# Fourteen dot products of a gathered-expert stage moved from VectorE to TensorE as diagonals

### What does this kernel compute?

```python
def peer(x2d, w_pq, sub_keys, peer_u, peer_v):       # x2d: normalised hidden rows, D = 2048
    q = (xp @ w_pq).reshape(m, PEER_HEADS, 2, PEER_HALF)
    s = jnp.einsum("thpc,pnc->thpn", q, sub_keys)
    ...                                              # top 16 of each half, top 16 of 256 sums
    gate = jax.nn.softmax(best_s, axis=-1)           # 8 heads x 16 = 128 experts for each token
    def experts(args):
        xb, ib, gb = args
        a = jnp.einsum("thkd,td->thk", peer_u[ib], xb)
        act = jax.nn.gelu(a, approximate=False) * gb
        return jnp.einsum("thk,thkd->td", act, peer_v[ib])
```

### What was edited?

In the first tile, slots 3, 11, 19, ... 107 (fourteen, every eighth) are no longer dots of VectorE. TensorE turns the gathered rows in sixteen 128x128 blocks into four PSUM banks; ScalarE places the four banks in SBUF, in weight buffers that the projections no longer use; TensorE multiplies the turned rows with the turned hidden tile `xTr` in sixteen accumulating products to a 128x128 result, whose diagonal holds the 128 dot products. VectorE takes the diagonal (product with the identity and the row's scale, summed along the row) seven slots later in its order. GpSimd's refill of such a buffer waits for the turning, not for VectorE. The order of the other dots, and the picking step behind every fourth slot, stays, but the step of a moved slot moves with it. ScalarE's exponential of the first prompt tile's gates comes behind the placing.

```diff
+DIAG, DIAGS, LATE = 3, 14, 7
...
+        def diag(k):
+            return k % UBUF[0] == DIAG and k < DIAGS * UBUF[0]
+
+        dots_order = sorted(range(2 * SLOTS), key=lambda k: k + LATE + 0.5 if diag(k) else k)
+        dots_before = {k: at for at, k in enumerate(dots_order)}
+        rowT = [wflat[:, n, :].rearrange("p (k n) -> p k n", k=KT) for n in range(2)]
... GpSimd
+                elif k >= UBUF[0] and diag(last_dot(u, k)):
+                    pool.wait_ge(ER.rows_turned, NP * (last_dot(u, k) // UBUF[0] + 1))
                 elif k >= UBUF[0]:
-                    pool.wait_ge(ER.u_free, last_dot(u, k) + 1)
+                    pool.wait_ge(ER.u_free, dots_before[last_dot(u, k)] + 1)
+                if t and s == 2:
+                    pool.wait_ge(ER.diag_done, DIAGS)
... TensorE, behind front(R)
+            def row_dots(m):
+                k = m * UBUF[0] + DIAG
+                pe.wait_ge(ER.u_loaded[ring(k)], landed(k))
+                for s in range(NP):
+                    if m:
+                        pe.wait_ge(ER.rows_placed, NP * (m - 1) + s + 1)
+                    for j in range(KP):
+                        d = (KP * s + j) * P
+                        last = pe.transpose(ps[:, s, j * P:(j + 1) * P], ER.urow[ring(k)][:, d:d + P], ident[:, :])
+                    last.then_inc(ER.rows_turned, 1)
+                if m >= 2:
+                    pe.wait_ge(ER.u_free, dots_before[k - 2 * UBUF[0]] + 1)
+                for s in range(NP):
+                    pe.wait_ge(ER.rows_placed, NP * m + s + 1)
+                    for j in range(KP):
+                        last = mm(ps[:, 4 + m % 2, 0:P], rowT[m % 2][:, KP * s + j, :], xTr[:, KP * s + j, 0:P],
+                                  start=(s + j == 0), stop=(KP * s + j == KT - 1))
+                last.then_inc(ER.diag_done, 1)
... ScalarE, behind front(R)
+            def place_rows(m):
+                if m >= 2:
+                    act.wait_ge(ER.diag_done, m - 1)
+                for s in range(NP):
+                    act.wait_ge(ER.rows_turned, NP * m + s + 1)
+                    act.activation(rowT[m % 2][:, KP * s:KP * (s + 1), :],
+                                   ps[:, s, :].rearrange("p (j n) -> p j n", j=KP), ACT.Copy).then_inc(ER.rows_placed, 1)
+            for m in range(DIAGS):
+                place_rows(m)
+            gate_exps(1)
... VectorE
+            def diagonal(k):
+                m = k // UBUF[0]
+                dve.wait_ge(ER.diag_done, m + 1)
+                dve.scalar_tensor_tensor(stage[:, 0, (m % 2) * P:(m % 2 + 1) * P], ps[:, 4 + m % 2, 0:P],
+                                         rstd[:, 1, 0:1], ident[:, :], ALU.mult, ALU.mult,
+                                         accum_out=rdots[:, 0, k:k + 1]).then_inc(ER.u_free, 1)
...
-            for k in range(2 * SLOTS):
-                dot(k)
+            for k in dots_order:
+                if diag(k):
+                    diagonal(k)
+                else:
+                    dot(k)
```

More of the change, by code:

```diff
@@ L119, in __init__ @@
         self.lfb_ready = sem(f"lfb_ready_{name}")
-        self.st_done = sem(f"st_done_{name}")
-        self.st_copied = sem(f"st_copied_{name}")
+        if streams:
+            self.st_done = sem(f"st_done_{name}")
+            self.st_copied = sem(f"st_copied_{name}")
         self.s_done = sem(f"s_done_{name}")
@@ L196, in __init__ @@
         self.y_summed = sem("y_summed")
+        self.rows_turned = sem("rows_turned")
+        self.rows_placed = sem("rows_placed")
+        self.diag_done = sem("diag_done")
 def build(nc, a):
@@ L891, in dense @@
                     last.then_inc(ER.d_done, 1)
+            def row_dots(m):
[16 more added lines that the diff above has]
+                last.then_inc(ER.diag_done, 1)
             front(S)
             front(R)
+            for m in range(DIAGS):
+                row_dots(m)
             for t in range(2):
@@ L1117, in _ @@
             front(R, stream_turns)
-            gate_exps(1)
             def place_pair(t):
@@ L1188, in place_table @@
                                ).then_inc(ER.g_placed, 1)
+            def place_rows(m):
[5 more added lines that the diff above has]
+                                   ps[:, s, :].rearrange("p (j n) -> p j n", j=KP), ACT.Copy).then_inc(ER.rows_placed, 1)
+            act.wait_ge(piece_done, R.after(PQ + NCH - 1))
+            for m in range(DIAGS):
+                place_rows(m)
+            gate_exps(1)
             place_pair(0)
```

### What did one profiled run look like?

How to read it: one execution, slowest core, us unless ns; L and a number is a source line. 1 busy time by engine, 2 the same in 40 slices (tenths; PEclk the granted TensorE clock), 3 DMA queues, 4 the chain that set the end, 5 groups by cost and what they waited for, 6 DMA issues and landing times.

```text
span 2835.0 us, 19569 instructions
## 1 busy us (share of the span) xinstructions
PE 2098.1 (74%) x6070; PEld 1056.1 (37%) x6070; DVE 1870.1 (66%) x2615; ACT 500.9 (18%) x1187; POOL 1254.9 (44%) x855
## 2 busy tenths in 40 slices
PE   7999999999999898988899920000341038999996
PEld 3665544444545443333344410000331025444443
DVE  1222000396777757657666899999999998666666
ACT  1212100112222210000001100000995243000000
POOL 2000000023444445435444367776777866454444
PEclk9999999999999999989999965555555568999998
DMA  9777688989999999999999999999999998999999
GB/s 362 282 289 260 211 292 300 309 331 366 367 396 398 402 377 382 409 395 393 411 384 374 409 389 407 407 408 385 383 405 411 422 367 303 409 405 410 409 404 353
DMA packets 271465, 1047.11 MB, mean 369 GB/s; under 512 B 19856, under 2 KB 19856, under 8 KB 203280
## 3 DMA queue, kind: packets, MB, share of 16 engines
q0 software_dynamic: 113792, 697.85, 61.1%
q1 hardware_dynamic: 154880, 343.97, 33.3%
q10 hardware_dynamic: 2704, 4.21, 0.4%
HBM read 1036.50 MB, written 9.45 MB: 369 GB/s over the span
## 4 chain that ended last, share of the span: by engine, by line
PE 39%; DVE 25%; DMA 24%; POOL 5%; issue 5%; ACT 1%; POOLq 0%; SPq 0%; DVEq 0%; ACTq 0%
PE ps L600 34%; DMA yTr<-in_peer_v,fold 12%; DVE bigs L1612 7%; DVE bigr L1612 6%; DMA bigr<-in_w_br_a 4%; DVE hr L1643 3%; POOL bigr L571 3%; DMA bigr<-in_w_out 2%; DMA bigs<-in_peer_v,idxnow 2%; DVE spare L1612 2%; DMA bigr<-in_w_in 2%; DVE pwork L1425 1%; PE ps L661 1%; PE ps L718 1%; DVE bigs L1549 1%
## 5 line engine op out<-in xcount | busy, mean ns | idle before, releaser
L600 PE MATMUL ps<-bigr 128*128 128x512 f32 x1920 | 862.1, 607 | 43.5 <-DMA bigr<-in_w_in 21.7
L600 PEld LDWEIGHTS ps<-bigr 128*128 128x128 f32 x1920 | 368.3, 195 | 497.4 <-issue 442.7
L524 POOL DMA_INDIRECT bigs<-in_peer_u,idxnow x128 | 230.7, 1802 | 551.1 <-DVE bigs L1559 531.8
L600 PE MATMUL ps<-bigr,bigs 128*128 128x512 f32 x896 | 406.1, 608 | 20.3 <-DMA bigr<-in_w_in 16.7
L1643 DVE SCALAR_TENSOR_TENSOR hr<-yTr,fold,hr 128x1024 f32<-128x1024 f32 x205 | 263.5, 1286 | 136.8 <-DMA yTr<-in_peer_v,fold 134.4
L1549 DVE SCALAR_TENSOR_TENSOR bigs<-bigs,acts 128x2048 f32<-128x2048 f32 x128 | 300.9, 2350 | 67.4 <-DMA bigs<-in_peer_v,idxnow 67.1
L1559 DVE SCALAR_TENSOR_TENSOR bigs<-bigs 128x2048 f32<-128x2048 f32 x128 | 293.0, 2290 | 63.8 <-DMA bigs<-in_peer_u,idxnow 62.4
L581 POOL DMA_INDIRECT yTr<-in_peer_v,fold x205 | 219.6, 1071 | 207.0 <-DVE hr L1643 197.6
L1612 DVE SCALAR_TENSOR_TENSOR bigr<-bigr 128x2048 f32<-128x2048 f32 x122 | 275.8, 2288 | 5.9 <-DMA bigr<-in_peer_u,fold 5.2
L571 POOL DMA_INDIRECT bigr<-in_peer_u,fold x122 | 237.4, 1946 | 51.3 <-issue 35.5
L600 PEld LDWEIGHTS ps<-bigr,bigs 128*128 128x128 f32 x896 | 170.5, 195 | 218.5 <-issue 212.3
(11 more groups left out here) (261 smaller groups left out, 2228.8 us busy)
## 6 DMA issues: line engine op xcount, KB each, us to landing
bigr<-in_w_in SPq DMA_DIRECT2D x160, 1024.0 KB
spare<-in_peer_v SPq DMA_DIRECT2D x96, 512.0 KB
bigr<-in_w_out SPq DMA_DIRECT2D x32, 1024.0 KB
bigr<-in_w_pq SPq DMA_DIRECT2D x32, 1024.0 KB
bigr<-in_w_br_a SPq DMA_DIRECT2D x16, 1024.0 KB
bigr<-in_w_br_b SPq DMA_DIRECT2D x16, 1024.0 KB
bigr<-in_peer_v SPq DMA_DIRECT2D x32, 512.0 KB
bigr<-in_ckT_a POOLq DMA_DIRECT2D x2, 2048.0 KB, 9.9
```

The costliest lines, as they stand in the source:

```text
L524: pool.indirect_dma_start(row, None, table[:, :], bass.IndirectOffsetOnAxis(ap=col, axis=0)).then_inc(loaded, 16)
L600: last = mm(ps[:, bank + t, :], src[:, k0 + k, t * P:(t + 1) * P], wring[:, s, k, :], start=(k0 + k == 0), stop=(k0 + k == kt - 1))
```

### How fast was the old version?

| | before |
|---|---|
| median of 3 runs | 2842.61 us (2839.32 to 2842.74) |
| span of the profiled execution | 2835.0 us |
| TensorE busy | 2098.1 us (74%) |
| VectorE busy | 1870.1 us (66%) |
| ScalarE busy | 500.9 us (18%) |
| GpSimd busy | 1254.9 us (44%) |
| moved by DMA | 1047.11 MB, mean 369 GB/s |

### Faster or slower?

| | before | after |
|---|---|---|
| median of 4 runs each | 2840.97 us (2837.07 to 2842.74) | 2826.9 us (2825.09 to 2833.06) |
| profiled execution's span | 2835.0 us | 2831.1 us |
| slots 2 to 127 of the first tile, first to last start | 322.2 us | 308.2 us |
| VectorE busy, whole span | 1870.1 us | 1845.3 us |
| TensorE busy, whole span | 2098.1 us | 2195.4 us |

What follows compares the result with a forecast made beforehand. VectorE was taken to pace the first tile's dots, the DMA engines some 3% behind. Of VectorE's 26 us gain the DMA engines let through 9 us; forecast 2833 us, 9.6 us less, range 2822 to 2842 us.

Steps and rivals of the forecast that it cites:

- The relief: First tile: fourteen dots of about 2.21 us leave VectorE, 31 us; fourteen 128x128 operations cost about 5 us; VectorE gains 26 us.
- VectorE as the pace, with the DMA engines 3% behind: First tile, slots 2 to 127: VectorE sets the pace at 2.58 us a slot; the DMA limit is only some 3% apart.
- The prediction's other sign: First tile: GpSimd waits for VectorE, 37.1 and 24.3 us, before it may refill a buffer.
- The cap on the gain: First 112 slots: 117 MB take 290 us at 405 GB/s, 281 at 418; the DMA engines let through 9 of 26 us.
- The DMA limit: First tile's gathers: no bytes saved; the rate can rise from 405 GB/s to 418 GB/s.
- the rest turns into waiting: First tile: what the DMA engines do not let through of VectorE's 26 us becomes waiting for rows.
- The new chain hidden: One turned row's TensorE and ScalarE work takes 11 us; its diagonal is due seven dots, 15 us or more, later.
- The sum behind the 11 us: One turned row: 32 transposes and products at about 0.25 us each, with ScalarE copies of 0.6 us between.
- The feared way to a slower kernel: Turned row's chain takes over 18 us, VectorE waits at diagonals, GpSimd holds later refills: 2852 us; slower given 0.08.
- The second tile gains nothing more: Second tile's dots: with VectorE still loaded by picking, they gain little or nothing more.

### Why was the prediction right, and where its sum was short?

**The main cause.** Before the change VectorE, not the DMA engines, set the pace of the first tile's 128 slots. Fourteen dots of 2.21 us less let the gathers run at 421 GB/s instead of 405, and 125 slots went from 322.2 to 308.2 us. That is as much as the medians fell, 14.1 us; the closeness is luck, as the interval of the whole gain is 9 to 18 us. The relief alone, with those fourteen dots merely cut short on VectorE and no work on TensorE, gave 306.5 us in the stage and 2823.6 us in all; the change with some 33 us of VectorE work put back took 327.4 us and 2848.0 us. The kernel before took 2841.7 us beside both.

**VectorE as the pace, with the DMA engines 3% behind: right; the distance was 4% (405 to 421 GB/s).** The trace shows VectorE 99% busy and the DMA share at 0.99 to 1.01 in the same stretches. What told them apart was that VectorE never waited for a row. The prediction's other sign, GpSimd's wait for VectorE, was weaker: for the buffers of `spare` it is 36.0 us in the changed kernel too, against 37.1 before, though the DMA engines are the limit there; only for the `bigs` buffers did it fall, from 24.3 to 2.3 us. The runs confirm the pace: 7.3 MB fewer gathered bytes left the stage of the kernel before at 322.2 us, but took 13.3 us off the changed one.

**The cap on the gain: right in kind, too small.** The relief was sized well: 26 us forecast, 24.8 us less VectorE busy time measured. Of it the prediction let through 9 us, and forecast 9.6 us in all; it was 14. The sum was short in the rate, in the number of slots and in a term that it left out.
- The DMA limit was read as 418 GB/s, and only the 112 slots up to the last moved dot were counted. When VectorE does not hold it back the rate is 421 GB/s in the steady part, and it stays so in 1900 to 1950 us. From the start of slot 2's dot to that of slot 127's, with the slower edges in it, the mean went from 403 to 417 GB/s. At 417 GB/s the 129.72 MB that were moved there before take 310.9 us instead of 322.2: 11.3 us.
- Nothing was counted for the rows fetched ahead. They had been landing early, 9.1 us after issue, and waiting; after the change they land 16.4 us after issue, just in time. In the stage 128.58 MB were moved instead of 129.72, and the 1.14 MB less, about one gather, are the other 2.7 us. This split comes from the DMA view of the two traces; no run isolates it.

**That the rest turns into waiting: right.** VectorE waited 10.2 us for rows in the changed kernel; with the 14.0 us that the stage became shorter, that is nearly all of the 24.8 us taken off it. When fourteen more dots were cut short on it, its waits grew to 36.6 us and the stage stayed at 307.8 us. The Trainium skill, "DMA: Bandwidth & Descriptors", section Specifications, gives a fabric ceiling of 435 GB/s for the sixteen engines; the flat 421 GB/s lies 3% below it, whatever VectorE did. The same section of the Trainium skill lists a limit of about 358 GB/s from HBM for each core, half of a stack's 716 GB/s for two cores. Here one core ran alone, and its gathers from HBM held 421 GB/s for 250 us; the measurement decides. What sets the 421 GB/s was not tested.

**The new chain hidden: right, with room.** It was put at 11 us for a row against a diagonal due 15 us or more later. Measured it is 8.2 us from landing to the last product, and the diagonal is taken 20.6 us after landing. The sum behind the 11 us was not right in its parts: it had 32 operations of TensorE with ScalarE's copies between them, and the trace has 48 (16 transposes in 3.67 us, and 32 instructions for the 16 products in 4.76 us), with the copies beside them. The feared way to a slower kernel, a chain of over 18 us that holds VectorE and the refills, did not occur: GpSimd did wait ten times for a row to be turned, 15.2 us in all, but the rate stayed at 421 GB/s. What the chain can cost is the difference between the changed kernel and the one with dots only cut short, 308.2 - 306.5 = 1.7 us.

**The second tile gains nothing more: right.** From slot 127 to 255 took 325.5 us before and 326.0 after, and 325.5 to 326.7 us in the five experiments, whatever had happened ahead of it. What follows began earlier, but did not quite keep its length: from the last dot to the end of the span it took 534.3 us before and 537.1 after, 540.2 with fourteen gathers halved in the changed kernel, and 533.4 to 536.4 in the other four. Whether a part of the saving is given back there stays open; there is one trace of each kernel.

### What carries over to other kernels?

A DMA share of 1.00 is no proof that the DMA engines set the pace. Look at whether the engine that uses the rows ever waits for one, at whether the rate is flat, and at how long a transfer lies between issue and landing: here 405 GB/s with swings from 358 to 431 and 9.1 us meant slack, a flat 421 GB/s and 16.4 us meant full. Before moving work off such an engine, size the gain by the next limit over the whole stage, the rows fetched ahead included (here 14.0 us of the 24.8 us taken off), and stop there, since more relief becomes waiting.

### What did the runs show of the hardware?

TensorE's granted clock in the first tile's stretch rose with little work: 0.50 (1.2 GHz) in 1700 to 1950 us before, with 0.69 us of products in 250 us, and a mean of 0.66 after, between its two levels, with 85.56 us busy. Sixteen transposes took 3.67 us there, 0.23 us each. The stage did not depend on it, as the chain of a row had 12 us to spare. The DMA rate showed one level: 420 to 422 GB/s in 1700 to 1950 us in all four kernels in which VectorE was relieved, with and without fewer bytes.
